# The variance product, the logarithm and the root one piece later in the tail of a recurrent pass

## The diff under test

In the tail's loop TensorE's variance product moves from just before piece 10 (Q0) to just before piece 11 (MV0). ScalarE's logarithm and exponential move from just before piece 11 to just before piece 12, and so behind the copy of MV0. VectorE's order stays.

```diff
@@ -1562,7 +1562,7 @@
                     if n == 8:
                         last_dve.wait(pe, "y", j)
                         last_pe.done(two(4, cst("center"), y_in(j)), "yc")
-                    if n == 10:
+                    if n == 11:
                         last_act.wait(pe, "sq", j)
                         last_pe.done(two(2, cst("headmean"), T3), "var")
                     if nxt and n < len(PIECES):
@@ -2118,7 +2118,7 @@
                     if n == 9:
                         last_pe.wait(act, "yc", j)
                         last_act.done(act.activation(T3, wide(4), ACT.Square), "sq")
-                    if n == 11:
+                    if n == 12:
                         last_pe.wait(act, "var", j)
                         last_act.done(act.activation(T3, wide(2), ACT.Ln, bias=cst("ln_eps")), "ln")
                         last_act.wait(act, "ln", j)
```

## The program it belongs to

```python
y = tm(y_f) + tm(flip(y_b))
y = y + bonus
mean = jnp.mean(y, axis=-1, keepdims=True)
var = jnp.mean(jnp.square(y - mean), axis=-1, keepdims=True)
y = ((y - mean) * lax.rsqrt(var + B_LN_EPS)).reshape(B, T, D).astype(h.dtype) * ln_g + ln_b
out = (y * g) @ w_out
```

## Baseline

| | |
|---|---|
| Median of 3 runs | 2509.25 us (2509.25 to 2512.89) |
| Profiled execution: its time / its span | 2513.44 us / 2511.6 us |
| TensorE matmul busy | 2335.3 us, 93% |
| VectorE busy | 1145.0 us, 46% |
| ScalarE busy | 526.5 us, 21% |
| Mean granted TensorE clock | 0.980 |

### Its profile

One profiled execution on the slowest core, in us unless ns is written; L12 is line 12 of the kernel. 1 busy time (PEld: TensorE's weight loads), 2 busy tenths in 40 slices (PEclk: granted clock), 3 DMA queues, 4 the chain that ended last, 5 costly groups with the idle time before them and its releaser, 6 DMA issues. The chain is left out here.

```text
span 2511.6 us, 55290 instructions
## 1 busy us (share of the span) xinstructions
PE 2335.3 (93%) x24844; PEld 1780.5 (71%) x24844; DVE 1145.0 (46%) x2005; ACT 526.5 (21%) x1069; POOL 212.0 (8%) x154
## 2 busy tenths in 40 slices
PE   6999889999999989996899889888999999999995
PEld 3666666777776756764777777776697789778883
DVE  4534687545455247664667666664610000000013
ACT  3201332000000020002555555542210000000001
POOL 0000340000000000001122222220010000000000
PEclk9999999999999999998999999998999999999997
DMA  8751251412221112331000000002086666666674
GB/s 342 282 221 53 102 215 63 168 67 77 75 80 70 65 54 82 109 118 41 5 24 24 25 25 25 25 22 107 15 319 222 247 217 226 223 231 236 248 278 169
DMA packets 57382, 326.29 MB, mean 130 GB/s; under 512 B 8632, under 2 KB 13256, under 8 KB 26552
## 3 DMA queue, kind: packets, MB, share of 16 engines
q1 hardware_dynamic: 45040, 286.00, 31.1%
q10 hardware_dynamic: 8648, 19.94, 2.1%
q0 software_dynamic: 3456, 16.78, 1.7%
HBM read 293.90 MB, written 28.78 MB: 128 GB/s over the span
## 5 line engine op out<-in xcount | busy, mean ns | idle before, releaser
L1029 PE MATMUL PS<-arena,ring 128*128 128x320 f32 x2656 | 734.3, 435 | 18.0 <-DVE arena L2669 13.4
L1029 PEld LDWEIGHTS PS<-arena,ring 128*128 128x128 f32 x2656 | 503.7, 191 | 236.3 <-issue 16.8
L1650 PE MATMUL PS<-arena,ring 128*128 128x144 f32 (+7 forms) x2816 | 407.3, 307 | 4.7 <-DMA ring<-in_k 4.7
L1650 PEld LDWEIGHTS PS<-arena,ring 128*128 128x128 f32 x2816 | 404.0, 190 | 8.5 <-DMA ring<-in_k 6.1
L2972 DVE TENSOR_TENSOR arena<-arena,PS 128x144 f32<-128x144 f32 (+7 forms) x88 | 29.1, 330 | 373.9 <-ACT arena L2155 373.8
L1675 PE MATMUL PS<-ring,arena 128*128 128x512 f32 (+1 forms) x384 | 155.5, 560 | 2.0 <-DMA ring<-in_exd 2.0
L1029 PE MATMUL PS<-arena 128*128 128x320 f32 x536 | 151.1, 432 | 0.0
L1029 PEld LDWEIGHTS PS<-arena 128*128 128x128 f32 x536 | 101.8, 190 | 42.4
L1675 PEld LDWEIGHTS PS<-ring,arena 128*128 128x128 f32 x384 | 71.4, 190 | 76.4 <-issue 71.5
L2155 ACT ACTIVATE arena<-PS 128x144 f32<-128x144 f32 (+7 forms) x88 | 27.4, 312 | 412.5 <-PE PS L1650 412.5
L930 POOL TENSOR_TENSOR arena<-arena,const 128x512 f32<-128x512 f32 (+1 forms) x24 | 22.0, 943 | 1007.3 <-DVE arena L2783 703.5
(11 more groups left out here) (382 smaller groups left out, 3008.8 us busy)
## 6 DMA issues: line engine op xcount, KB each, us to landing
ring<-in_k SPq DMA_DIRECT2D x144, 1024.0 KB, 5.0
arena<-in_k SPq DMA_DIRECT2D x47, 1024.0 KB, 11.6
ring<-in_exd SPq DMA_DIRECT2D x32, 1408.0 KB, 6.2
ring<-in_ffd SPq DMA_DIRECT2D x8, 1408.0 KB, 5.9
rkv_s<-arena ACTq DMA_DIRECT2D x24, 320.0 KB, 4.1
expert_rows<-arena POOLq DMA_DIRECT2D x4, 1536.0 KB, 11.6
x<-in_x SPq DMA_DIRECT2D x2, 2560.0 KB, 9.8
ring<-rows_s SPq DMA_DIRECT2D x20, 256.0 KB, 3.2
```

The lines of the kernel that those rows point to most:

```text
L1029: m = pe.matmul(out, lhs[:, k], rhs[:, k], start=k == 0, stop=k == count - 1)
L1650: m = pe.matmul(PS[:, k % 4, t * CAP:t * CAP + cap], w[:, kt, t * P:(t + 1) * P], xe[:, kt, 0:cap], start=kt == 0, stop=kt == KT - 1)
```

## Forecast, written ahead of the run

The next pass's first TensorE product was taken to wait for VectorE in each tail. Seven passes at -0.1 to +0.1 us each, the eighth unchanged, under 1 us in all, gave 2509.3 us, between 2507.5 and 2512.3.

## On the chip

Change in run time: +0.17%.

| | before | after |
|---|---|---|
| Median | 2509.29 us (22 runs) | 2513.98 us (22 runs, 2507.88 to 2523.75) |
| Ratio, 95% interval | | 1.0017 (1.001 to 1.0025) |
| Profiled execution: time / span | 2513.44 / 2511.6 us | 2510.80 / 2509.0 us |
| Mean granted TensorE clock, profiled execution | 0.980 | 0.981 |
| Pieces' order in the tail | var, Q0, MV0 | Q0, var, MV0 |

The kernel is slower by 0.17% (0.10% to 0.25%), some 4 us; the medians differ by 4.7 us. The pair of profiled executions shows the opposite by 2.6 us, so neither trace may be read by its total. They are read here stage by stage, and the spread of the runs is looked at beside them.

A forecast was written before the change was run, and what follows sets the result against it.

The forecast's parts named there:

- within 0.2%: Whole kernel: time changes by no more than 0.2% either way, chance 0.88; faster beyond that 0.05, slower 0.07.
- The schedule of the tail stays: each pass changes by at most 0.1 us.: Tails of the seven passes with a following pass: each changes by -0.1 to +0.1 us, under 1 us in all.
- Q0 moves into idle time, MV0 comes half a microsecond earlier.: TensorE, tail: Q0 (0.69 us) runs from about 1603.4, variance product still at about 1604.0, MV0 at 1605.27.
- All pieces behind MV0 come no later than before: Tail, behind MV0: the Q1 copy and all other pieces should come no later than before.
- taken from slack: ScalarE's root, tail: ready some 1.15 us later, before VectorE reads it at 1608.15; slack falls to about 0.1 us.
- the idle time saved in front of the variance product therefore returns as waiting there: TensorE: the 1.27 us idle before the variance product reappears before the next pass's first product, which waits for VectorE.
- -0.1 to +0.1 us: Change forecast for each of seven passes with a following pass; the eighth keeps its order; under 1 us in all.
- The rival that was named: ScalarE's root 0.7 us later than reckoned, every pass: 7 x 0.7, about 2514.5 us; slower by over 0.2%, chance 0.07.

## Afterwards

### Why the prediction was wrong

**The outcome.** The changed kernel is slower by 0.17% (ratio 1.0017, 1.001 to 1.0025), 2513.98 us against 2509.29 us. The prediction was no change, 2509.3 us with a range of 2507.5 to 2512.3 us; its class "within 0.2%", at a chance of 0.88, did come, its range did not. The cause is TensorE's granted clock, which is lower in the changed kernel, while the schedule of the tail (the end of each recurrent pass, where the pass is normalised and the next one is prepared) is as long as before. The mean granted clock of the changed kernel's 22 runs is 0.9792, that of the kernel before 0.9816. With products of constants put into TensorE's idle stretches in the seven tails that prepare a next pass, and nothing else changed, the changed kernel took 2508.36 us, ratio 0.9996 (0.9988 to 1.0005), at a mean clock of 0.9831.

**Where the clock is lost** is shown by traces alone. In the changed kernel TensorE's idle time is gathered at the end of each tail, 0.91 us and 1.23 us shortly before the next pass, and in its profile the clock fell from 2.4 to 1.2 GHz behind two of seven tails; the 80 first products of the next pass took 3.77 us behind the fall shown instead of 2.55 us. In profiles of three kernels with TensorE's new order and no fill at the end (the change, the change with a fill early in the tail, TensorE's half alone) 9 of 21 tails are followed by a fall. In those of five with the old order or with the last idle stretches filled it is 0 of 35. That speaks for the gathered idle time as the reason, but does not prove it: two of the three profiles with falls are the slowest of their 12 runs, and three of the five without are the fastest or third fastest. By time, filling the end alone (2509.56 us, 1.0007, 0.9992 to 1.0021) and filling the early idle time alone (2511.25 us, 1.0006, 0.9993 to 1.0019) cannot be told apart. A rival stays open: the eighth pass, whose order the change leaves alone, had some 20 us at half clock in the profile of the kernel before, some 7 us in that of the changed kernel, and none in that of the changed kernel with the last two idle stretches of its tails filled. How much of the loss in the unprofiled runs lies there is not known.

**The runs agree with the clock in size.** Each run lists its mean granted clock; for the kernel before, this is known for the 58 runs that were timed beside the experiments. At equal clock the kernels are nearly level: 2508.8 us with the change against 2508.6 us before at 0.982, 2511.3 against 2510.6 at 0.981, 2512.9 against 2511.5 at 0.980. A straight line through all these runs gives 1.5 us for 0.001 of clock, so the difference of 0.0023 to 0.0024 is worth about 3.5 us. The rest, 1.0 us with a standard error of 0.4, is not assigned. The traces give a somewhat larger share: one fall of the changed kernel costs 1.2 to 1.3 us, and 5 us at a mean clock of 0.66 lose 5 x 0.34 / 2509 = 0.0007 of the mean, so 0.0023 are some three to four falls more per run, about 4 us. This is an estimate, and it takes all of the loss to be such falls.

**"The schedule of the tail stays: each pass changes by at most 0.1 us."** Right. VectorE's scaling, the step that reads ScalarE's root, comes 9.35 us behind the sum that opens the tail in both kernels, in all seven tails. In one tail the root was reckoned ready at about 1608.05, and the scaling that waits for it started at 1608.05 (all times of that tail are 0.1 us earlier in the new trace).

**"Q0 moves into idle time, MV0 comes half a microsecond earlier."** Right. Q0 and MV0 are TensorE products that prepare the next pass; Q0 was to run before the variance product instead of behind it. It started at 1603.30, the variance product at 1603.92, and MV0 at 1605.20.

**"All pieces behind MV0 come no later than before", and the root's delay is "taken from slack".** The first is true, but it missed that VectorE's copy of Q1, which stands in front of the scaling, came 1.0 us earlier (7.73 instead of 8.74 us behind the sum), since Q0's copy no longer waits for the variance product. So the delay was not taken from idle slack alone: moving the variance product, TensorE's half of the change, earned a microsecond per tail, and moving the logarithm and the root behind the copy of MV0, ScalarE's half, spent it. With TensorE's half alone the scaling came 8.34 us behind the sum and the kernel took 2503.00 us, ratio 0.9975 (0.9963 to 0.9987). Carried through, this step would still have given "no change" for both halves together, so it is not the one that failed.

**The step that failed** is "the idle time saved in front of the variance product therefore returns as waiting there", at no cost: the sum of "-0.1 to +0.1 us" per pass has no term for the clock. It counted idle time by its length and not by its place. TensorE's idle time in the last 2.6 us of a tail grew from 0.98 us to 2.1 us, and the runs show a mean granted clock lower by 0.0023 to 0.0024 in its place, about 3.5 us; one fall behind a tail cost 1.2 to 1.3 us. The rows before gave no price for that, since all seven stretches behind a tail ran at a clock of 1.00 there. But the eighth pass of the same trace, at a mean clock of 0.53 over 22 us, showed that the clock does fall in this recurrence. The rival that was named, a root 0.7 us late in every pass, came out near the measured time (2509.3 + 7 x 0.7 = 2514.2 us, not the 2514.5 us written) by a mechanism that did not happen: with the wait for the root left at 0.93 us and TensorE kept busy, the cost was gone.

**The range** was too narrow as well: it took the 3.6 us between three runs of before as the whole noise. The 22 runs of the kernel before spread over 11 us and the changed kernel's over 16 us, and the correlation of time with mean granted clock in the latter is -0.92.

The Trainium skill, page "TensorE: Matmul & The Clock Gate", Part 1, says that the gate has two states, 1.2 and 2.4 GHz, that it is set by how busy TensorE has been recently, and that its window runs free of the kernel's start, so that the same kernel differs from run to run. The traces agree: the changed kernel's seven tails, in all of which the scaling comes 9.35 us behind the sum, were followed by a fall in two cases and not in five. The same page's section "HAM oscillation — how this bites in real kernels" tells of a loop with one long idle gap in each round. Here no gap in the tail was longer than 1.23 us, and the clock fell all the same.

### What to carry to other kernels

When a reordering turns a wait in one place into a wait in another, ask what stands around the new place: behind several short waits of TensorE close together its clock fell here in some passes, at 1.2 to 1.3 us each time with the change. A change with two halves on two engines should be predicted half by half: here one half alone, TensorE's, was worth about 6 us, and the other spent it. And where runs differ by their granted clock, compare times at equal clock before looking for a cause in the schedule, and see where a profiled run stands among its kernel's runs; one profiled pair had the wrong sign here, and another pair set the slowest of 12 runs against the fastest of 12.

### What the runs showed of the hardware that was not expected

A fall of the clock is not bound to a long wait, nor to every repetition of the same idle pattern: it came behind two of seven equal tails with the change, behind four of seven with TensorE's half alone (idle 1.05 and 0.48 us), and behind none in the profile of the kernel before (idle 1.27, 0.35 and 0.98 us, spread over the tail). With TensorE's half alone a fall cost more than with the change: three passes with one last 68.36, 68.18 and 68.47 us, a plain one 66.63 us. With all idle stretches of the changed kernel filled, 12 runs spread over 5.0 us, against 16 us over its 22 runs without fills; with only the last two stretches filled, 12 runs still spread over 13.6 us.

In the kernel before, the one stretch at half clock in the recurrence is not behind a tail but inside the eighth pass, some 20 us from about 1717. Before the clock fell there, TensorE had stood idle 0.84 us before 1714.37 and 0.34 us before 1716.63. In the changed kernel with the last two stretches filled it stood idle 0.69, 0.16 and 0.34 us at the same place, and the clock stayed at 1.00. Why it falls there in some executions and not in others is open.

Some passes, such as the one of 68.70 us that starts at 1394.83 in the kernel before and the one of 69.00 us in the changed kernel, are about a microsecond longer at a full clock. In each of these two TensorE stands idle once or twice, 0.82 us in the first and 0.41 and 0.55 us in the second, and waits for nothing that the profile shows; the cause is open.
